# Attention epilogues of a two-layer trunk: numerators in two buffer pairs, denominators copied by VectorE, later score jobs, and five store buffers

## What was changed

In layer 0's attention VectorE copies the denominators as well as the numerators, into the tile of the other partitions' half; ScalarE then takes one logarithm and one exponential of a whole 128-partition tile for each pair of heads. Logarithm, exponential and product lie up to one, two and four units after the stream's end, where before they lay at zero, zero and two. In layer 1 the numerators of D go into one of two buffer pairs by the head's parity, are copied one unit earlier (before the last `sums`), and the product, the square, the `S` job and what follows come 4 to 6 units later; the wait is now on the head two before. VectorE's end-of-stream copies stand ahead of the mask and of the product in a unit. `W` jobs of layer 1 are put ahead of the `O` jobs, and `O` jobs start at `u0 + LA + 22`. In layer 0's projection the staging ring has 5 buffers instead of 3.

```diff
@@ -142,7 +142,7 @@
-    SLOTS = [dict(z=6, st=2, SQ=3, R=3, STG=3, zn=1, t=1, x=3), dict(z=6, st=2, SQ=3, R=3, STG=3, zn=3, t=2, x=4)]
+    SLOTS = [dict(z=6, st=2, SQ=3, R=3, STG=5, zn=1, t=1, x=3), dict(z=6, st=2, SQ=3, R=3, STG=3, zn=3, t=2, x=4)]
@@ -472,7 +472,7 @@
                 if kind == 'D':
-                    fixed[self.last[s] + LA + (10 if (ci, h) == (3, 3) else 15)] = ('S', ci, h)
+                    fixed[self.last[s] + LA + (10 if (ci, h) == (3, 3) else 21)] = ('S', ci, h)
@@ -503,14 +503,18 @@
                 seq += ([a] if a else []) + ([('W', b, 0)] if b is not None else [])
+            if l == 1:
+                seq.sort(key=lambda j: j[0] == 'O')
             u0, u1 = self.cstart[ci], self.cstart[ci + 1]
-            lo = u0 + LA + (5 if l == 0 else 16) if ci else u0 + (32 if l == 0 else 34)
+            lo = u0 + (LA + 5 if l == 0 else 6) if ci else u0 + (32 if l == 0 else 34)
...
                 at = max(at, lo + i * (u1 - lo) // len(seq))
+                if l == 1 and j[0] == 'O':
+                    at = max(at, u0 + LA + 22)
@@ -540,26 +544,30 @@
...
             if kind == 'B' or (kind == 'A' and h % 2 == 1):
-                self.fin2.setdefault(g + 2, []).append(s)
+                late = 0 if ci in (1, 4) or g + 4 >= self.G else 2
+                self.fln.setdefault(g + late // 2, []).append(s)
+                self.fexp.setdefault(g + late, []).append(s)
+                self.fin2.setdefault(g + 2 + late, []).append(s)
...
             if kind == 'D':
+                self.finn.setdefault(g - 1, []).append(s)
...
                 self.drb.setdefault(g + 3 + step, []).append(s)
-                self.dcm.setdefault(g + (11 if step else 7), []).append(s)
-                self.dsq.setdefault(g + (12 if step else 8), []).append(s)
+                self.dcm.setdefault(g + (15 if step else 7), []).append(s)
+                self.dsq.setdefault(g + (16 if step else 8), []).append(s)
...
                 self.sex.setdefault(x + step, []).append((ci, h))
-                self.smx.setdefault(x + step + (step > 0), []).append((ci, h))
+                self.smx.setdefault(x + 2 * step, []).append((ci, h))
@@ -694,7 +702,7 @@
     R = [ring(179, 3, 2048, F32), ring(105, 3, 2048, F32)]
-    STGB = [ring(185, 3, 1024), ring(111, 3, 1024)]
+    STGB = [ring(185, 3, 1024) + ring(165, 2, 1024), ring(111, 3, 1024)]
@@ -724,7 +732,7 @@
     accC = ring(148, 2, 2048, F32)
-    numD = ring(160, 2, 2048, F32)
+    numD = [ring(160, 2, 2048, F32), ring(154, 2, 2048, F32)]
@@ -1177,7 +1185,7 @@
                         e.wait_ge(sm.h, sm[key])
-                acc[bb] = [(ACN, (l, s, bb))] + ([(ACL, (l, s, bb))] if kind in 'AB' else [])
+                acc[bb] = [(ACN, (l, s, bb))] 
@@ -1450,10 +1458,6 @@
-            def den_ln(kind, s, N, bb, src, h):
-                nlo, dlo = (0, 64) if h % 2 == 0 else (64, 0)
-                e.activation(DEN[kind][nlo:nlo + 64, 0:N], src[dlo:dlo + 64, 0:N], AF.Ln).then_inc(ACL.h, ACL.up((l, s, bb)))
@@ -1465,24 +1469,17 @@
                     e.activation(ebf[:, :], libt[h % 2][:, :], AF.Exp).then_inc(EBX.h, EBX.up(h))
-                for s in A.fin1.get(g, []):
+                for s in A.fln.get(g, []):
                     kind, ci, h = A.streams[s]
-                    if kind not in 'AB':
-                        continue
                     N = CH[ci][1]
-                    e.wait_ge(PVD.h, PVD[l, A.last[s]])
-                    if kind in lnheld:
-                        e.wait_ge(MIX.h, MIX[l, lnheld[kind]])
-                        del lnheld[kind]
-                    if kind == 'A':
-                        den_ln('A', s, N, 4, pb[4], h)
-                        if h % 2 == 0:
-                            continue
-                        e.wait_ge(ACL.h, ACL[l, s, 4])
-                    else:
-                        den_ln('B', s, N, 5, pb[5], 0)
-                        den_ln('B', s, N, 6, pb[6], 1)
-                        e.wait_ge(ACL.h, ACL[l, s, 6])
+                    b = 4 if kind == 'A' else 6
+                    e.wait_ge(ACN.h, ACN[l, s, b])
+                    e.activation(DEN[kind][:, 0:N], DEN[kind][:, 0:N], AF.Ln).then_inc(ACL.h, ACL.up((l, s, b)))
+                for s in A.fexp.get(g, []):
+                    kind, ci, h = A.streams[s]
+                    N = CH[ci][1]
+                    b = 4 if kind == 'A' else 6
+                    e.wait_ge(ACL.h, ACL[l, s, b])
@@ -1726,6 +1723,41 @@
                     evict(j)
+                for s in A.finn.get(g, []):
+                    ci, h = A.streams[s][1:]
+                    e.wait_ge(PVD.h, PVD[l, A.last[s], 'num'])
+                    if s >= 4:
+                        e.wait_ge(MIXT.h, MIXT[A.streams[s - 4][1:]])
+                    for b in (0, 1):
+                        e.tensor_copy(numD[h % 2][b][:, :], pb[4 + b][:, :]).then_inc(ACN.h, ACN.up((l, s, 4 + b)))
+                for s in A.fin1.get(g, []):
+                    kind, ci, h = A.streams[s]
+                    N = CH[ci][1]
+                    e.wait_ge(PVD.h, PVD[l, A.last[s]])
+                    if kind == 'A':
+                        if h % 2 == 0 and 'A' in numheld:
+                            e.wait_ge(MIX.h, MIX[l, numheld['A']])
+                        nlo = 64 * (h % 2)
+                        dlo = 64 - nlo
+                        e.tensor_copy(NUM['A'][nlo:nlo + 64, 0:N], pb[4][nlo:nlo + 64, 0:N])
+                        e.tensor_copy(DEN['A'][nlo:nlo + 64, 0:N], pb[4][dlo:dlo + 64, 0:N]).then_inc(ACN.h, ACN.up((l, s, 4)))
+                    elif kind == 'B':
+                        if 'B' in numheld:
+                            e.wait_ge(MIX.h, MIX[l, numheld['B']])
+                        for b in (0, 1):
+                            r = slice(64 * b, 64 * b + 64)
+                            d = slice(64 - 64 * b, 128 - 64 * b)
+                            e.tensor_copy(NUM['B'][r, 0:N], pb[5 + b][r, 0:N])
+                            e.tensor_copy(DEN['B'][r, 0:N], pb[5 + b][d, 0:N]).then_inc(ACN.h, ACN.up((l, s, 5 + b)))
+                    elif kind == 'C':
+                        if 'C' in numheld:
+                            e.wait_ge(MIX.h, MIX[l, numheld['C']])
+                        for b in (0, 1):
+                            e.tensor_copy(accC[b][:, :], pb[4 + b][:, :]).then_inc(ACN.h, ACN.up((l, s, 4 + b)))
+                    else:
+                        if s >= 2:
+                            e.wait_ge(DRB.h, DRB[A.streams[s - 2][1:]])
+                        e.tensor_copy(denD[:, :], pb[6][:, :]).then_inc(ACN.h, ACN.up((l, s, 6)))
@@ -1749,33 +1781,6 @@
                     MIX.now[l, ci, 'last'] = MIX.n
-                for s in A.fin1.get(g, []):
-                    kind, ci, h = A.streams[s]
-                    N = CH[ci][1]
-                    e.wait_ge(PVD.h, PVD[(l, A.last[s], 'num') if kind == 'D' else (l, A.last[s])])
-                    if kind == 'A':
-                        if h % 2 == 0 and 'A' in numheld:
-                            e.wait_ge(MIX.h, MIX[l, numheld['A']])
-                        nlo = 64 * (h % 2)
-                        e.tensor_copy(NUM['A'][nlo:nlo + 64, 0:N], pb[4][nlo:nlo + 64, 0:N]).then_inc(ACN.h, ACN.up((l, s, 4)))
-                    elif kind == 'B':
-                        if 'B' in numheld:
-                            e.wait_ge(MIX.h, MIX[l, numheld['B']])
-                        for b in (0, 1):
-                            r = slice(64 * b, 64 * b + 64)
-                            e.tensor_copy(NUM['B'][r, 0:N], pb[5 + b][r, 0:N]).then_inc(ACN.h, ACN.up((l, s, 5 + b)))
-                    elif kind == 'C':
-                        if 'C' in numheld:
-                            e.wait_ge(MIX.h, MIX[l, numheld['C']])
-                        for b in (0, 1):
-                            e.tensor_copy(accC[b][:, :], pb[4 + b][:, :]).then_inc(ACN.h, ACN.up((l, s, 4 + b)))
-                    else:
-                        if 'D' in numheld:
-                            e.wait_ge(MIXT.h, MIXT[numheld['D']])
-                        for b in (0, 1):
-                            e.tensor_copy(numD[b][:, :], pb[4 + b][:, :]).then_inc(ACN.h, ACN.up((l, s, 4 + b)))
-                        e.wait_ge(PVD.h, PVD[l, A.last[s]])
-                        e.tensor_copy(denD[:, :], pb[6][:, :]).then_inc(ACN.h, ACN.up((l, s, 6)))
@@ -1789,23 +1794,23 @@
                     kind, ci, h = A.streams[s]
+                    num = numD[h % 2]
...
                     e.wait_ge(DRB.h, DRB[ci, h])
-                    TT(numD[0][:, :], numD[0][:, :], recD[0][:, :], ALU.mult).then_inc(DS.h, DS.up((ci, h, 0)))
-                    STT(numD[1][:, :], numD[1][:, :], lamt[:, 3:4], recD[1][:, :], ALU.mult, ALU.mult).then_inc(DS.h, DS.up((ci, h, 1)))
+                    TT(num[0][:, :], num[0][:, :], recD[0][:, :], ALU.mult).then_inc(DS.h, DS.up((ci, h, 0)))
```

(16 more changed lines are left out.)

## The program it belongs to

```python
# layer 0: A = latent attention (8 heads, keys of 96), B = 2-D neighbourhood attention (8 heads)
o_a = softmax(q_a @ k_all.T * 96 ** -0.5) @ v_all
o_b = softmax(concat(q_b @ k_nb.T * 0.125 + bias, q_b @ k_ctx.T * 0.125)) @ concat(v_nb, v_ctx)
# layer 1: C = windowed GQA with a sink logit (8 heads), D = differential attention (4 heads)
o_c = softmax(concat(q_c @ k_band.T * 0.125, q_c @ k_ctx.T * 0.125, sink)) @ values
p = softmax(q_d @ k_d.T * 0.125)                 # two maps, c = 0, 1
o_d = (p[:, :, 0] - lam * p[:, :, 1]) @ v_d
o_d = rms_norm(o_d, subln_g) * (1 - lam_init)
x = x + g1 * (concat(o_a, o_b) or concat(o_c, o_d)) @ w_out
x = x + g2 * swiglu(modulate(x, norm2_g, sh2, sc2), w_gate, w_up, w_down)
```

## The kernel as it stood

| what | value |
|---|---|
| time, median of 3 runs | 2577.94 us (2567.67 to 2578.37) |
| profiled execution, its own time | 2573.33 us |
| its span on the slowest core (core 5) | 2571.8 us |
| TensorE busy | 2301.1 us, 89% |
| ScalarE busy | 1334.7 us, 52% |
| VectorE busy | 966.7 us, 38% |
| chain of waits, by engine | PE 68%, ACT 9%, issue 7%, DMA 6%, DVE 5% |
| 386 to 450 us (attention, layer 0): PE, ACT, DVE busy | 54.34, 60.39, 19.20 of 64 us |
| 1736 to 1800 us (attention, layer 1): PE, ACT, DVE busy | 57.22, 49.26, 23.24 of 64 us |
| 128 to 193 us (projection, layer 0): PE, ACT, DVE busy | 52.80, 44.50, 54.69 of 65 us |
| 900 to 964 us (FFN, layer 0): PE, ACT, DVE busy | 63.49, 7.99, 22.19 of 64 us |

### Its profile

The page is one execution under the profiler, slowest core; times in us unless marked ns, Lnnn a source line. Parts: engine busy times, 40 slices in busy tenths (PEclk is TensorE's granted clock), DMA queues, the critical chain, the costliest instruction groups (busy, mean ns, idle before and its releaser), DMA issues.

```text
span 2571.8 us, 39876 instructions; the slowest of 8 cores (2547.5 to 2571.8 us)
## 1 busy us (share of the span) xinstructions
PE 2301.1 (89%) x11932; PEld 975.9 (38%) x11932; DVE 966.7 (38%) x1622; ACT 1334.7 (52%) x1869; POOL 496.1 (19%) x525
## 2 busy tenths in 40 slices
PE   2889788888888999999998998988998979999999
PEld 1333323333333444444474443322232234444444
DVE  2687442332334231323236782333333432322221
ACT  1667799897987111111114767877878732011110
POOL 3553111111010102021115881211001000000000
PEclk9999899999999999999999999999999989999999
DMA  9765495888375936555365424969344462313201
GB/s 180 133 106 97 77 167 103 141 132 137 97 157 153 308 95 102 119 82 119 64 175 144 129 85 66 134 97 140 70 83 158 129 220 87 103 52 95 70 26 58
DMA packets 305741, 301.68 MB, mean 117 GB/s; under 512 B 129984, under 2 KB 211520, under 8 KB 304832
## 3 DMA queue, kind: packets, MB, share of 16 engines
q1 hardware_dynamic: 141792, 222.72, 28.8%
q0 software_dynamic: 163744, 76.41, 25.9%
HBM read 314.76 MB, written 88.08 MB: 157 GB/s over the span
## 4 chain that ended last, share of the span: by engine, by line
PE 68%; ACT 9%; issue 7%; DMA 6%; DVE 5%; SPq 2%; POOL 2%; ACTq 0%; DVEq 0%; POOLq 0%
PE ps L1314 25%; PE ps L1328 12%; PE ps L1208 9%; ACT arena L1451 6%; PE ps L1171 4%; PE ps L1076 4%; PE ps L1238 3%; PE ps L1167 3%; PE ps L1221 2%; PE ps L1061 2%; DMA arena<-xT 2%; DMA arena<-l_w_in 1%; DMA arena<-arena 1%; ACT arena L1455 1%; DMA xs<-arena 1%
## 5 line engine op out<-in xcount | busy, mean ns | idle before, releaser
L1451 ACT ACTIVATE arena<-ps 128x1024 bf16<-128x1024 f32 (+2 forms) x784 | 754.3, 1002 | 160.1 <-PE ps L1171 67.8
L1314 PE MATMUL ps<-arena 128*128 128x512 bf16 (+1 forms) x3168 | 649.6, 368 | 1.1 <-DMA arena<-wg_s 1.1
L1208 PE MATMUL ps<-arena 128*128 128x512 bf16 (+6 forms) x1712 | 454.8, 366 | 35.0 <-DVE arena L1776 23.5
L1314 PEld LDWEIGHTS ps<-arena 128*128 128x128 bf16 x3168 | 310.3, 98 | 339.1 <-issue 7.3
L1535 ACT ACTIVATE arena<-ps 128x512 bf16<-128x512 f32 (+1 forms) x198 | 113.8, 575 | 499.7 <-PE ps L1314 499.5
L1328 PE MATMUL ps<-arena 128*128 128x512 bf16 (+1 forms) x1584 | 324.5, 367 | 6.8 <-DVE arena L1824 6.8
L1824 DVE TENSOR_TENSOR arena<-ps,arena 128x512 bf16<-128x512 f32 (+1 forms) x198 | 131.1, 662 | 503.2 <-PE ps L1314 477.1
L923 POOL TENSOR_TENSOR arena<-arena 128x512 bf16<-128x512 f32 (+1 forms) x112 | 111.3, 1005 | 878.8 <-DMA arena<-xs 546.6
L1076 PE MATMUL ps<-arena 128*128 128x512 bf16 (+1 forms) x936 | 218.5, 381 | 37.3 <-DVE arena L1645 8.5
L1167 PE MATMUL ps<-arena 96*128 96x512 bf16 (+1 forms) x592 | 181.5, 389 | 54.2 <-ACT arena L1451 44.5
L1208 PEld LDWEIGHTS ps<-arena 128*128 128x128 bf16 x1712 | 145.9, 98 | 207.4 <-issue 108.9
(11 more groups left out here) (139 smaller groups left out, 2120.1 us busy)
## 6 DMA issues: line engine op xcount, KB each, us to landing
arena<-xs SPq DMA_DIRECT2D x288, 256.0 KB, 3.5
arena<-l_ada_w POOLq DMA_DIRECT2D x48, 512.0 KB, 9.0
xs<-arena SPq DMA_DIRECT2D x96, 256.0 KB, 2.8
arena<-xT SPq DMA_DIRECT2D x64, 256.0 KB, 7.1
wg_s<-l_ffn_w_gate POOLq DMA_DIRECT2D x44, 256.0 KB, 8.5
wu_s<-l_ffn_w_up POOLq DMA_DIRECT2D x44, 256.0 KB, 9.5
wd_s<-l_ffn_w_down POOLq DMA_DIRECT2D x44, 256.0 KB, 9.0
arena<-wg_s SPq DMA_DIRECT2D x44, 256.0 KB, 6.8
```

What stands on the lines that cost most here:

```text
L1208: ins = e.matmul(pb[bb][:, c0:c1], v, p_, start=begin, stop=fin, skip_group_check=True)
L1314: ins = e.matmul(pb[b][:, 0:N], w[:, f, c * 128:(c + 1) * 128], h[:, c, 0:N], start=(c == 0), stop=(c == 7))
L1451: e.activation(dst, src, AF.Exp, scale=SC[kind]).then_inc(FREE_A[b0].h, FREE_A[b0].up((l, 'u', g)))
```

## Expected

ScalarE was taken to bound layer 0's attention, TensorE layer 1's, VectorE with ScalarE layer 0's projection; FFNs untouched. Gains of 14, 24 and 4 us sum to 42 us (1.6%): 2536 us, range 2512 to 2562.

## Timing with the edit

Faster: a run takes 0.64% less time than it did.

The changed kernel took 2556.61 us (median of 20 runs) where the kernel before took 2575.62 us (median of 20): a ratio of 0.9936, with a 95% interval of 0.9919 to 0.9953, about 16 us (19 us between the two medians).

A forecast was written before the change was run, and what follows sets the result against it.

The forecast's parts named there:

- the first term: Layer 0's attention, where ScalarE sets the pace: about 22 us of logarithm work goes, 14 us of it counted as gained.
- The rival: Layer 0's attention: doubled copies hold banks, TensorE stalls 1 us at some 60 stream ends; about 2600 us; slower over 0.5%: 0.03.
- The second term: Layer 1's attention, TensorE-paced: about 44 us of waits for copies and the S job nearly all go; ScalarE leaves 24 us.
- The third term: Layer 0's projection: VectorE waits 5.9, 2.9 and 7.1 us for staging buffers; sharing the limit with ScalarE, perhaps 4 us gained.

## Review

### Why the prediction was right and wrong

The forecast was 2536 us, 42 us less; the measured gain was 16 us, about 0.64%, and the time of 2556.61 us lies inside the range but far from the forecast. The three terms were 14 us in layer 0's attention, 24 in layer 1's, and 4 in layer 0's projection, all gains. They measured 25.0 us lost, 31.9 gained and 11.3 gained. That the time came out inside the range is luck: the first term was off by 39 us, and the two others gave back 15 of them.

The step that failed is the first. It read that ScalarE sets the pace in layer 0's attention, that 22 us of logarithms go, and that 14 of them would be gained. The work did go: on core 0 the logarithms of that stage fell from 44.0 to 23.5 us. But the stage became 25.0 us longer, 561.8 for 536.8 us. The sum priced VectorE's copies as an 0.6 us delay for a bank "while ScalarE no longer holds it", and ScalarE's work as if it could start when ScalarE was free. It left out the new dependence: the logarithm now reads what VectorE copies, and it stands in ScalarE's instruction order ahead of the next unit's exponential. In the chunk with the context streams it was issued at the unit in which the stream ends. There ScalarE stood idle for 14.7 us before 16 logarithms, where it had stood for 0.8 us.

That is the main cause of the measured outcome, and it was isolated as far as the place of the work goes. The changed kernel with nothing but these logarithms, exponentials and products of the second chunk one to two units later took 541.5 us in the stage instead of 561.8, and that chunk took 137.6 us instead of 157.1, with the same copies on the same engine. So some 20 of the 25 us lost are the place of these three steps in the order of the engines. On core 0 the idle time before the logarithms fell by 7.8 us and that before the exponentials by 9.5, of 21.7 us that the chunk became shorter. With ScalarE reading the denominators out of PSUM as before, and all else of the change in place, the kernel took 2528.94 us (ratio 0.9828 to the kernel before): without the new way of the denominators the change gains 44 us.

The rival, that the copies themselves hold VectorE and the banks, is true for a smaller part. It was named in the prediction as the strongest way to a slower end, at 1 us for each of 60 stream ends. With ScalarE reading PSUM as before, and each numerator half tile copied twice, the stage took 545.3 us against 536.3 without: 9.0 us for 80 copies of 0.63 us each (50.8 us of VectorE's time), most of it where output-projection jobs wait for VectorE to empty their bank. Even with its logarithms of the second chunk moved, the new scheme took 541.5 us in this stage where ScalarE reading PSUM took 536.3: moving 20 us of work from the engine that sets the pace did not pay for 51 us on one that was a third busy. Against that kernel it won 7.2 us in the first two chunks and lost 12.3 in the last two and the tail. Two losses are seen there: the copies, which by themselves cost 8.2 us in these last parts, and the waits of the logarithms for them. On core 0 the logarithms of the whole stage still waited 22.5 us, in place of 5.2 where ScalarE read PSUM, though all but those at the stage's very end now stood one unit behind the copies. How the 5 us divide between the two was not measured.

The stage was also less ScalarE-bound than its average said. In the kernel before, the third chunk's 100 units took 134.6 us on core 0, and ScalarE stood idle for 20.3 of them before its exponentials, for want of scores; in the second chunk it was 12.6 of 141.0 us. A saving on ScalarE is worth less where it already waits for TensorE.

The second term, 24 us for layer 1, was right in its mechanism for the copies of D and the `S` job, and too small. The stage fell by 31.9 us. With the two buffer pairs and the earlier copy alone it fell by 24.0, so that was the better part of the whole. The term had counted about 44 us of waits as nearly all removable and taken 20 back for ScalarE. Both were off. The 44 held the wait for the copies of C, which nothing in the change touches: on core 0 it was 10.8 us over the stage before and 9.5 after, and the last head's `S` job waited 8.6 us after as it had 7.4 before. What went is the wait for D's copies, 22.7 us, and the other waits of `S` jobs. What was given back was not ScalarE's: the matmuls of the adaLN jobs, put one behind another, waited 14.9 us where before they had waited 4.7, 11.6 of it for their weights. TensorE's matmuls themselves took some 10 us less on this core, and the granted clock of the stage, mean of the cores, was 0.99 where it had been 0.97. The 20 us for ScalarE show in no row.

The third term, 4 us for the projection, was undersized. VectorE's waits for stored buffers were 15.9 us, and 11.3 us came off the stage; with five buffers as the only edit it was 11.5. The prediction took ScalarE for a second limit that would absorb most of it. The largest wait for ScalarE in the same rows rose only from 25.5 to 29.0 us, so it absorbed little.

### What to carry to other kernels

When work moves to another engine, count the new wait as well as the work: an instruction that depends on another engine's result blocks everything behind it in its own engine's order. Put it far enough behind its source that the source has ended, and in every branch of the plan; here the one chunk left at zero units became 15 us longer, and one unit of distance still left waits. Price each term by the stage's own rows: a wait that the change removes whole (a ring with too few slots, a copy one unit too late) came off here at most of its size, and a wait that the change does not touch belongs in no sum.

### What the runs showed of the hardware

A stall of ScalarE by 1.4 us at one stream's end looked small, but with 16 logarithms so placed in 158 us TensorE's granted clock on core 0 fell from 0.98 to 0.91 in that chunk, and was 0.99 when the waits before the logarithms were halved, 14.7 to 6.9 us (mean of the cores 0.97, 0.92 and 0.98). The clock records of the latter two kernels hold only the full and the half level, 2.4 and 1.2 GHz. The same count of score matmuls was busy 51.8 us with all the stalls and 46.4 with half:

```profile
L1175 PE MATMUL ps<-arena 96*128 96x512 bf16 (+1 forms) x160 | 51.8, 408 | 20.8 <-ACT arena L1459 20.5
```

```profile
L1175 PE MATMUL ps<-arena 96*128 96x512 bf16 (+1 forms) x160 | 46.4, 371 | 11.5 <-ACT arena L1459 10.9
```

In the Trainium skill, the page "TensorE: Matmul & The Clock Gate", section "HAM oscillation — how this bites in real kernels", tells of waits between bursts of matmuls that send the clock back to half speed each time. The trace agrees in the direction, for waits on ScalarE rather than on a DMA; which single wait made the clock fall was not looked at.

A copy out of PSUM took as long for half the partitions as for all: 688 ns for 64x512 (the denominator copies of layer 0) and 686 ns for 128x512 (the numerator copies of layer 1), in the changed kernel:

```profile
L1743 DVE COPY arena<-ps 64x512 f32<-64x512 f32 x25 | 17.2, 688 | 0.3
```

```profile
L1732 DVE COPY arena<-ps 128x512 f32<-128x512 f32 x26 | 16.8, 686 | 82.1 <-PE ps L1216 77.2 <-PE ps L1229 4.9
```

So VectorE spent 50.8 us on 80 half tiles of denominators. The Trainium skill, page "DVE: scalar operands, raw-bit mode, write accounting and state across instructions", in its opening lines, says that an instruction runs in lockstep over all 128 partitions; the two durations agree with that.
